# At most three ring transfers under way in a weight-streaming decoder layer

## What was changed

SyncE gets one more wait. Before it issues ring granule n (n from 3 on), it waits until granule n - 3 of the ring has landed whole, that is, until all 16 DMA engines have reported their part of it. The ring keeps its 11 places, and the wait for granule n - 11 to have been used stays. The transfers outside the ring have no such wait of their own. Both parts of the last granule are issued after the one wait.

```diff
+ON_THE_WAY = 3
...
                 if n >= RING:
 
                     sp.wait_ge(granule_used, ring_order[n - RING] + 1)
+                if n >= ON_THE_WAY:
+
+                    at, turn = (n - ON_THE_WAY) % RING, (n - ON_THE_WAY) // RING
+                    sp.wait_ge(granule_landed[at], DMA * (turn + 1))
                 if g < G_END - 1:
                     sp.dma_start(ring[:, n % RING, 0:source.shape[-1]], source).then_inc(granule_landed[n % RING], DMA)
                     continue
```

## What the kernel has to compute

```python
for l in range(DEPTH):                      # DEPTH = 1, D_MODEL = 2048, SEQ = 256
    h = rmsnorm(x, g[0])
    proj = h @ w_in[l]                      # 2048 x 7168
    ...                                     # dilated attention (8 heads), HGRN2 (8 heads)
    mix = jnp.concatenate([attn, hg], axis=-1) @ w_out[l]      # 2048 x 2048
    x = x + rmsnorm(mix, g[1])
    hc = rmsnorm(x, g[2])
    mn = rmsnorm(mem, g[3])
    cq = (hc @ w_cq[l]).reshape(B, S, CROSS_HEADS, CROSS_HEAD_DIM)
    ck, cv = jnp.split(mn @ w_ckv[l], 2, axis=-1)              # 2048 x 4096
    ...                                     # cross-attention into 256 memory tokens
    x = x + rmsnorm(co, g[4])               # co uses w_co, 2048 x 2048
    hf = rmsnorm(x, g[5])
    gate, up = jnp.split(hf @ w_gate_up[l], 2, axis=-1)        # 2048 x 11264
    y = (jax.nn.silu(gate) * up) @ w_down[l]                   # 5632 x 2048
    x = x + rmsnorm(y, g[6])
```

## Baseline

| what | value |
| --- | --- |
| time, median of 3 runs | 875.8 us (873.68 to 878.67) |
| profiled execution | 875.56 us, span 873.8 us on core 1 (cores 865.8 to 873.8 us) |
| PE busy | 608.0 us, 70% |
| DVE busy, ACT busy | 75.1 us, 66.9 us |
| bytes moved by DMA | 286.39 MB, mean 328 GB/s |
| queue q1 (all of the ring) | 285.37 MB, 97.5% of 16 engines' span |
| chain that ended last | DMA 72%, PE 25%, DVE 1%, issue 1% |

### Its profile

How to read it: one execution, slowest core, us unless ns; L and a number is a source line. 1 busy time by engine, 2 the same in 40 slices (tenths; PEclk the granted TensorE clock), 3 DMA queues, 4 the chain that set the end, 5 groups by cost and what they waited for, 6 DMA issues and landing times.

```text
span 873.8 us, 7991 instructions; the slowest of 8 cores (865.8 to 873.8 us)
## 1 busy us (share of the span) xinstructions
PE 608.0 (70%) x3595; PEld 211.7 (24%) x3595; DVE 75.1 (9%) x149; ACT 66.9 (8%) x129; POOL 9.8 (1%) x28
## 2 busy tenths in 40 slices
PE   5999988996676765966656555666656666666565
PEld 2666775882010221710011000000000010000000
DVE  3100561120020100100010000000000000000000
ACT  4100321110030100100010000000000000000000
POOL 2200000000000000000000000000000000000000
PEclk9999999997575677875556555555555555555556
DMA  9999999999999999999999999999999999999993
GB/s 282 337 341 336 317 330 338 340 328 337 337 342 338 341 332 337 336 332 335 335 335 334 333 335 330 333 330 333 335 333 336 329 341 337 326 339 333 331 334 122
DMA packets 42052, 286.39 MB, mean 328 GB/s; under 512 B 4839, under 2 KB 6163, under 8 KB 10398
## 3 DMA queue, kind: packets, MB, share of 16 engines
q1 hardware_dynamic: 41378, 285.37, 97.5%
q0 software_dynamic: 448, 0.36, 0.2%
q10 hardware_dynamic: 194, 0.16, 0.1%
HBM read 285.60 MB, written 0.27 MB: 327 GB/s over the span
## 4 chain that ended last, share of the span: by engine, by line
DMA 72%; PE 25%; DVE 1%; issue 1%; ACT 0%; SPq 0%; ACTq 0%; DVEq 0%
DMA ring<-in_w_gu 23%; DMA ring<-in_w_down 14%; DMA ring<-in_w_gu_last 9%; DMA ring<-in_w_ck 8%; DMA ring<-in_w_out 7%; PE bank L436 7%; DMA ring<-in_w_cq 4%; DMA ring<-in_w_co 4%; PE bank L349 4%; DMA ring<-in_w_cv 3%; PE bank L378 3%; PE bank L365 3%; PE bank L650 2%; PE bank L327 2%; PE bank L356 2%; PE bank L343 1%
## 5 line engine op out<-in xcount | busy, mean ns | idle before, releaser
L650 PE MATMUL bank<-ring,early 128*32 128x512 f32 (+1 forms) x768 | 166.2, 961 | 105.1 <-DMA ring<-in_w_gu 77.8
L349 PE MATMUL bank<-ring,early 128*32 128x512 f32 x600 | 141.3, 1038 | 82.5 <-DMA ring<-in_w_down 51.9
L650 PEld LDWEIGHTS bank<-ring,early 128*32 128x32 f32 x768 | 19.7, 139 | 248.4 <-DMA ring<-in_w_gu 172.7
L349 PEld LDWEIGHTS bank<-ring,early 128*32 128x32 f32 x600 | 15.2, 139 | 203.7 <-DMA ring<-in_w_down 115.1
L436 PE MATMUL bank<-h_t,ring 128*128 128x256 f32 x256 | 57.4, 382 | 0.0
L436 PEld LDWEIGHTS bank<-h_t,ring 128*128 128x128 f32 x256 | 48.0, 190 | 12.3 <-issue 5.3
L378 PE MATMUL bank<-att_t,rows 128*128 128x128 f32 x320 | 39.6, 287 | 1.2 <-issue 0.6
L378 PEld LDWEIGHTS bank<-att_t,rows 128*128 128x128 f32 x320 | 38.7, 203 | 2.6 <-issue 1.8
L356 PE MATMUL bank<-ring,early 128*32 128x512 f32 x128 | 23.4, 820 | 18.0 <-DMA ring<-in_w_ck 17.2
L349 PE MATMUL bank<-ring,mix_t 128*32 128x512 f32 x104 | 24.3, 1024 | 16.1 <-DMA ring<-in_w_out 16.1
L356 PE MATMUL bank<-ring,wide_t 128*32 128x512 f32 x128 | 20.7, 770 | 10.5 <-DMA ring<-in_w_cv 10.5
(11 more groups left out here) (152 smaller groups left out, 286.1 us busy)
## 6 DMA issues: line engine op xcount, KB each, us to landing
ring<-in_w_gu SPq DMA_DIRECT2D x64, 1024.0 KB, 33.1
ring<-in_w_down SPq DMA_DIRECT2D x43, 1024.0 KB, 32.9
ring<-in_w_gu_last SPq DMA_DIRECT2D x32, 768.0 KB, 24.7
ring<-in_w_q SPq DMA_DIRECT2D x16, 1024.0 KB, 24.2
ring<-in_w_cq SPq DMA_DIRECT2D x16, 1024.0 KB, 32.8
ring<-in_w_ck SPq DMA_DIRECT2D x16, 1024.0 KB, 32.8
ring<-in_w_cv SPq DMA_DIRECT2D x16, 1024.0 KB, 33.1
ring<-in_w_co SPq DMA_DIRECT2D x16, 1024.0 KB, 32.8
```

The costliest lines, as they stand in the source:

```text
L349: mm = nc.tensor.matmul(tile(to, j), operand, w[:, j * NB:(j + 1) * NB], start=first, stop=last)
L650: mm = nc.tensor.matmul(tile(to[half], k, width), op_t[:, i, OWN * j:OWN * (j + 1)], w[:, k * width:(k + 1) * width], start=c == 0, stop=c ...
```

## Measured

The kernel needs nearly the same time, 0.37% more.

The kernel took 878.19 us (median of 21 runs, 876.55 to 892.94) against 876.06 us for the kernel before (median of 21, 872.81 to 889.1). The ratio is 1.0037, with a 95% interval of 1.0021 to 1.0052: a little slower, where 0.7% faster was forecast. Medians are over all runs; ratios leave the disturbed runs out.

A forecast was written before the change was run, and what follows sets the result against it. The weight stream was taken to bound the kernel, with a granule landing every 3.2 us. Holding the engines' lead to 3 us instead of 8.8 saves 5.8 us: 875.8 - 5.8 = 870.0 us, range 862 to 880 us.

The forecast's parts named there:

- bound by its weight stream: Whole stream: TensorE needs 1.94 us for a granule, then idles until the next lands, one every 3.2 us.
- three transfers of a granule (1 MB) on the way keep the engines fed: Ring queue: two transfers still queued hold 6.4 us, against about 2 us from a landing to the next granule's first bytes.
- the end of the stream is ragged: Last 16 us of the stream, 852 to 868 us: the average engine is 8.8 us ahead of the last.
- the same bytes then land that much earlier: End of stream: lagging engines speed up as leading ones pause; the lead falls from 8.8 to 3 us, saving 5.8 us.
- The side that was held for unlikely: Whole kernel: slower by over 0.5%, given a chance of 0.18.
- The prediction's own way to a slower end: Some 270 granules: pauses not taken up, or a changing last engine, lose 0.03 us each, 8 us in all, giving 884 us.

## Afterwards

### Why the prediction was wrong

It forecast 870.0 us, 0.7% faster, in a range of 862 to 880 us. The measured 878.19 us lie in the range, but on the other side: 0.37% slower.

- **That the kernel is bound by its weight stream, and that three transfers of a granule (1 MB) on the way keep the engines fed: right.** TensorE still idles ahead of its granules (109.9 us in all in the gate and up steps, 105.1 before), and the DMA engines were 98.2% busy on the ring's queue (97.5% before). With a limit of two instead of three the kernel took 991.25 us, 13% more, so three suffice and two do not.
- **That the end of the stream is ragged because the 16 DMA engines of a core have drifted apart, and that the limit would end this: right.** In the kernel before, the first and the last engine reported a granule 14.4 us apart (mean of granules 200 to 239 of 273); with the limit 2.0 us. The lead of the mean engine (the mean time of a granule's 16 reports) over the last one, at granule 270, fell from 8.4 to 1.7 us, 6.7 us where 5.8 was forecast. The Trainium skill says in DMA: Bandwidth & Descriptors, section Queues, rings and completion order, that each DMA engine has a ring of its own and that completion is not in order across them. The trace agrees, with 14.4 us between the first and the last engine's report on one transfer.
- **That the same bytes then land that much earlier, because a lagging engine speeds up as leading engines pause: wrong, and this is the step that failed.** It took the end of the stream, where the kernel before landed a granule every 2.48 us instead of every 3.2 us, as bandwidth handed over in full. It is the ceiling of one engine: eight packets of 8 KB at 0.31 us. That is 22% less per granule, and only for the engines that lag; those that pause lose everything meanwhile. With the limit standing only ahead of the last 32 granules, one core's rate fell from 335 to 170 GB/s while the spread closed, the interval of its last engine fell only from 2.47 to 1.87 us per 768 KB granule, and the kernel took 1.0031 times the time before. The lag had been removed by holding the mean engine back (6.1 us later at granule 270) and not by bringing the last one forward (0.6 us earlier, as at granule 230, before the limit acts).
- **The side that was held for unlikely came true in its sign.** The prediction's own way to a slower end was pauses that no engine takes up, 0.03 us on each granule, 8 us in all. The mean engine was 8.5 us later at granule 270, so the loss along the way was sized about right. But the prediction added them to a time whose ragged tail would have stayed; the tail went, and of the 8 us the time shows 2 to 3.

The main cause of the measured outcome, stated outright: the end is set by the last DMA engine, which had work queued all along, and holding the others back did not bring it forward. The change put the mean engine 8.5 us later at granule 270 and the last one 1.8 us later, where the forecast needed it 5.8 us earlier. With the limit ahead of the last 32 granules alone, with waits ahead of every 16th granule only, and with a limit of six instead of three, the last engine came 0.6, 0.7 and 0.9 us earlier, less than the 1.2 to 2.4 us by which two traces of the same code differ at granules 200 and 150, and the kernel took 1.0031, 1.0038 and 1.0008 times the time before. What lagging engines gain at their ceiling while others pause they have in the kernel before as well, at the end, when the leading ones have run out of work. The waits ahead of every 16th granule leave a full queue in between and cost the same as the wait ahead of every granule, so the short queue is not what costs.

What stays open. Over the whole stream the ceiling doesn't bind: an engine lands its part every 3.2 us on average and could do so every 2.48 us. Why the last one takes up so little of what the others leave when they are held all along, no run here shows. Nor is it shown where the last 2 to 3 us come from. The trace of the change loses 4.8 us on the last engine between granules 200 and 270, at a low rate between 700 and 800 us (2590 GB/s for all cores against 2683). But the kernel with waits ahead of every 16th granule lost as much time without this (2660 GB/s; 1.0 us on the last engine), and the same stretch with the same kernel on another chip had 2694 GB/s.

The remainder differs from chip to chip. Where the kernel before takes 864.7 us its engines drift only half as far apart, 7.6 us, and the change took 0.9995 times its time (0.9983 to 1.0007). Two kinds of chip don't prove that the drift decides.

In the traces of the change the 16 engines hardly look idle; the mean time of an 8 KB packet between 50 and 200 us rose from 391.0 to 394.3 ns instead, mean over the cores. Engines that are held close together might disturb each other. Against this stands the other chip: there the engines were held as close (1.9 us), the packets took 387.7 ns against 387.6, and the mean engine lost only 2.0 us. Or the records put short pauses into the packets. For this speaks the limit of two: with 13% more time for the same bytes the engines still look 95% busy between 200 and 800 us, and the mean packet of 8 KB takes 416 ns instead of 387. Neither is decided.

### What to carry to other kernels

A ragged tail of a stream over 16 DMA engines is seen at the end but built up along the way: the leading engines have done their share early. Holding them back takes away their lead, and here the last engine came at most 1.7 us earlier near the end, where 5.8 us were forecast. So ask what would make the last engine finish earlier, and count what each engine does, not only the empty area at the end. A shallower queue cost at most 0.4% down to three transfers of 1 MB and 13% at two. So a limit is worth having only if the shorter latency, 9.4 instead of 33 us, serves something else.

### What the hardware showed that was not expected

- Drift between a core's 16 DMA engines grows slowly: in the kernel before a spread of 2 to 3 us over the first 20 granules, 6.5 to 9.7 us at granules 60 to 119, and 12 to 18 us at the end (means of each core). It grows little behind granule 180 (14.3 us there on the mean of the cores, 14.9 at the end). It is about half as large on one of the other chips, with the same program.
- All engines look 100% busy while they drift. The busy share (1.00 from 200 to 800 us) can't show it; the times of the 16 reports on one granule can.
- One engine moves 8 KB in 0.309 us at best (0.307 in a few records), 26.5 GB/s, which makes an estimate of 424 GB/s for 16. Under the load of all cores the mean is 388 ns, and this mean is made by a minority: from 50 us on, two thirds of the 8 KB packets of the kernel before take 0.32 us or less, and the rest take up to 1 us and more. The Trainium skill's HBM Reference, section Specifications (TRN2), says that a core streaming alone reaches about 425 GB/s, bounded by its 16 DMA engines, and that the two cores of a pair share the bandwidth of their memory. The estimate from the trace agrees with the first. The rates of neighbouring cores of the kernel before from 500 to 600 us fit the second, though they don't show it: 332 and 333, 340 and 340, 336 and 336, 338 and 336 GB/s.
- The same kernel takes 875 to 876 us on some chips and 864 to 865 us on others. Only ratios measured on one chip could be used for differences of half a per cent.
